# Inverse square roots of all norms as exp(-0.5 ln v): two ScalarE passes in place of a ScalarE square root and a VectorE reciprocal

## The chip, the cores and the metric

The kernel runs as one program on 1 core of one Trainium2 chip. The metric is the device time of one execution in microseconds (us), as the median over several runs. ACT is ScalarE, DVE is VectorE, PE is TensorE with PEld its weight loads, POOL is GpSimd, and SP issues most DMAs.

## The reference: what is computed

One inference step of a two-layer network for 128 context tokens and 512 latent tokens, all in fp32, width 1024. Each layer normalises its input, applies one wide projection and feeds three branches: a long convolution by FFT, a two-direction RWKV-7 time mixing, and a differential attention. The branches are gated, merged, and projected back. Five kinds of norm need an inverse square root:

```python
def _rmsnorm(x, g, eps=NORM_EPS):
    xf = x.astype(F32)
    y = xf * lax.rsqrt(jnp.mean(xf * xf, axis=-1, keepdims=True) + eps)
    return (y * g.astype(F32)).astype(x.dtype)
...
    kk = heads(k * p["rw_kk"].astype(F32))
    kk = kk * lax.rsqrt(jnp.sum(kk * kk, axis=-1, keepdims=True) + 1e-12)
...
    y = ((y - mu) * lax.rsqrt(var + RW_GN_EPS)).reshape(B, L, RW_W)
...
    q = _rmsnorm(q.reshape(B, L, DA_H, 2, DA_DH), p["da_gq"])
    k = _rmsnorm(k.reshape(B, L, DA_H, 2, DA_DH), p["da_gk"])
...
    o = _rmsnorm(o, p["da_gsub"], 1e-5) * (1.0 - lam_init)
```

## The kernel before

Activations lie with channels on the 128 partitions and the 640 tokens (512 latent, 128 context, T = 640) along the free axis. A norm over channels is therefore a matmul of the squares with a matrix of ones: PE leaves the sums in PSUM, already copied to every partition, as a 128x640 tile. ACT turns that tile into a root, DVE inverts it, and DVE multiplies. So each inverse root is a full 128x640 pass on each engine.

The order of work on each engine is written out by hand, engine by engine, and engines wait on named semaphores. The stages of one layer, with the names that the change touches:

- Layer start. PE has summed the squares of x (`sums_ready`). ACT takes the root (line 1275, into `u_x[0]`, signal `rt_ready`), then copies a weight slot to `lora` (line 1284), which also waits for the layer's parameters to land (`par_in`, a DMA that POOL issues once the layer has begun, `x_ready`). DVE inverts (line 1676), waits for `par_in`, makes the modulation columns (line 1681), and multiplies x (line 1690); ACT scales that into `h` (line 1311), and PE's first projection tile waits for each piece of `h`.
- Queries and keys, 8 tiles a layer: `qk_root` (line 1373) on ACT, `normed` (line 1804) on DVE. PE runs projection tiles (`z_tile`, 32 matmuls) in between.
- The attention heads, 4 a layer: `head_root` (line 1444) on ACT and `head_normed` (lines 1874 to 1877) on DVE. On PE the order is tile `wl`, `head_sums(0)` and `(1)`, tile `al`, `head_sums(2)` and `(3)`, then tiles `rk0` and `rr0` of the time mixing. A `head_sums(n)` with n of 2 or more waits for the root two before it (`ort_ready`).
- Time mixing, 4 blocks j a layer. PE: tile `rk`, `norm_sums(j-1)`, tile `rr`, `norm_squares(j-1)`, the sums of k squared (`kk_ss`), tile `rv`, then `low_rank(j, 0)`, which waits for two roots, since it writes over the PSUM banks that they read:

```python
                    wide_mm(4, bones, kksq).then_inc(kk_ss, 1)
                    z_tile(f"rv{j}")
...
                        pe.wait_ge(grt_ready, j)
                    pe.wait_ge(kk_rt, j + 1)
                    low_rank(j, 0)
```

  The two are `norm_root(j-1)` (line 1489, the output norm of the block before) and the root for k (line 1519), back to back on ACT. Ahead of them ACT squares k (line 1515), and that square is what the sums of k wait for.
- Merge. PE runs two tiles of the merge gates and `norm_squares(3)`, then waits for the last `norm_root(3)` (`grt_ready`) before the first branch projection, which reuses that PSUM bank. ACT has a tanh (line 1604) ahead of that root.

A function on ACT needs its table set loaded. The loads are put in by the build, as ACT_TABLE_LOAD ahead of an activation whose function is not in the active set; copies, squares and affine passes need none.

Of the kernel before, what the change touches and what calls it, by code (L numbers as in the profile page):

```python
# [16 lines left out]
ACT = mybir.ActivationFunctionType  # L17
AX = mybir.AxisListType

DEPTH, D, S, P, PAST = 2, 1024, 512, 128, 128  # L20
# [6 lines left out]
DH = 64  # L27
# [74 lines left out]
EPS_NORM, EPS_KK, EPS_GN, EPS_SUB = range(4)  # L102
# [29 lines left out]
def build(nc, A):  # L132

    ctx = ExitStack()
    with ctx:
# [8 lines left out]
        def signal(name):  # L144

            per_layer.append(sem(name))
            return per_layer[-1]
# [25 lines left out]
        def tile(buf, j):  # L173
            return buf[:, j * T:(j + 1) * T]

        def pcol(name, i=0, n=1):
            o = PCOL[name][0] + i
            return par[:, o:o + n]

        def dcol(name, i=0, n=1):  # L180
            o = DCOL[name][0] + i
            return drv[:, o:o + n]
# [5 lines left out]
        def eps(i):  # L188
            return cst[:, CCOL["eps"][0] + i:CCOL["eps"][0] + i + 1]
# [19 lines left out]
        u_x = [sA(T) for _ in range(2)]  # L209
# [24 lines left out]
        rr = [sB(T) for _ in range(2)]  # L234
# [12 lines left out]
        tC = [sC(T) for _ in range(6)]  # L247
# [24 lines left out]
        kksq, kkrt, gth = AKQ[1][:, 0:T], AKQ[1][:, T:2 * T], AKQ[0][:, 0:T]  # L272
# [9 lines left out]
        def wide(b):  # L282
            return ps[:, 512 * b:512 * b + T]
# [15 lines left out]
        def halves64(d):  # L299
            return slice(64 * d, 64 * d + 64), slice(64 - 64 * d, 128 - 64 * d)  # L300
# [67 lines left out]
        def ringslot(i):  # L368
# [31 lines left out]
        sq_ready, sq_used, rt_ready = signal("sq_ready"), signal("sq_used"), signal("rt_ready")  # L400
# [7 lines left out]
        rot_full, qk_done, v_done, kP_ready, rms_full, rms_rt = (signal(n) for n in ("rot_full", "qk_done", "v_done", "kP_ready", "rms_full", "rms_rt"))  # L408
# [5 lines left out]
        osq_ready, oss_full, ort_ready = signal("osq_ready"), signal("oss_full"), signal("ort_ready")  # L414
# [3 lines left out]
        lora_copied, tw_ready, kk_sq, kk_ss, kk_rt, v_ready = (signal(n) for n in (  # L418
            "lora_copied", "tw_ready", "kk_sq", "kk_ss", "kk_rt", "v_ready"))
# [12 lines left out]
        fin_ready, mu_full, mu_sub, gsq_ready, gss_full, grt_ready, yb_ready, AR_ready = (signal(n) for n in (  # L432
            "fin_ready", "mu_full", "mu_sub", "gsq_ready", "gss_full", "grt_ready", "yb_ready", "AR_ready"))
# [809 lines left out]
        def _(act):  # L1243
            step = Steps(act, act_step)
            A_ = nc.scalar.activation
# [24 lines left out]
            for l in range(DEPTH):  # L1270
# [1 line left out]
                act.wait_ge(x_ready, l + 1)  # L1272
                act.sem_inc(begun, 1)
                act.wait_ge(sums_ready, l + 1)
                A_(u_x[0], wide(1), ACT.Sqrt, scale=1.0 / D, bias=eps(EPS_NORM)).then_inc(rt_ready, 1)
                act.wait_ge(par_in, l * 16 + 16)

                def z_full(name):
                    act.wait_ge(w_used, used(l, ("z", name)))
                    return wide(2 * (ZORDER.index(name) % 2))  # L1280
# [36 lines left out]
                def lin(name, dst, w1, b):  # L1317

                    z = z_full(name)
                    A_(dst, z, ACT.Identity, scale=w1, bias=b).then_inc(lin_ready, 1)  # L1320
# [48 lines left out]
                def qk_root(n):  # L1369
                    act.wait_ge(rms_full, n + 1)  # L1370
                    if n >= 2:
                        act.wait_ge(zn_ready, n - 1)
                    A_(rr[n % 2], wide(4), ACT.Sqrt, scale=1.0 / DH, bias=eps(EPS_NORM)).then_inc(rms_rt, 1)  # L1373

                for n in range(2 * JT):
                    z = z_full(("aq", "ak")[n % 2] + str(n // 2))
                    if n >= 2:

                        act.wait_ge(zn_ready, n - 1)
                        act.wait_ge(rms_full, n - 1)  # L1380
                    A_(zc[n % 2], z, ACT.Copy).then_inc(step.next(), 1)
                    A_(sq[n % 2], z, ACT.Square).then_inc(rms_sq, 1)
                    act.wait_ge(rms_sq, n + 1)
                    act.sem_inc(z_free[ZORDER.index(("aq", "ak")[n % 2] + str(n // 2)) % 2], 1)
                    if n >= 1:
                        qk_root(n - 1)
                qk_root(2 * JT - 1)
                for j in range(JT):
                    z = z_full(f"av{j}")
# [50 lines left out]
                def head_root(n):  # L1440
                    act.wait_ge(oss_full, n + 1)
                    if n >= 2:
                        act.wait_ge(onorm_done, n - 1)
                    A_(rr[n % 2], wide(4 + 2 * (n % 2)), ACT.Sqrt, scale=1.0 / (2 * DH), bias=eps(EPS_SUB)).then_inc(ort_ready, 1)

                act.wait_ge(lam_ready, 1)
                A_(dcol("ls", 2, 2), dcol("ls", 0, 2), ACT.Exp).then_inc(lam_exp, 1)
# [13 lines left out]
                def head_square(hd_):  # L1461
                    if hd_ >= 2:
                        act.wait_ge(oss_full, hd_ - 1)
                    A_(sq[hd_ % 2], tile(yc, hd_), ACT.Square).then_inc(osq_ready, 1)
# [3 lines left out]
                head_square(1)  # L1468
                lin("wl", tw, dcol("ommu", 12), 0.0)
                head_root(0)  # L1470
                head_square(2)
                head_root(1)
                head_square(3)
                lin("al", tal, dcol("ommu", 13), 0.0)
                act.wait_ge(tw_lin, 1)
                A_(tw, tw, ACT.Tanh).then_inc(tw_ready, 1)
                head_root(2)
                head_root(3)
                act.wait_ge(ort_ready, HEADS)
                act.sem_inc(act_phase, 1)  # L1480

# [4 lines left out]

                def norm_root(j):
                    act.wait_ge(gss_full, j + 1)
                    A_(tC[2], wide(6), ACT.Sqrt, scale=1.0 / 64, bias=eps(EPS_GN)).then_inc(grt_ready, 1)

                def low_rank_tanh(j, d):
                    act.wait_ge(la_full, 2 * j + d + 1)
# [16 lines left out]
                for j in range(JT):  # L1509
# [6 lines left out]
                    if j >= 1:  # L1516
                        norm_root(j - 1)
                    act.wait_ge(kk_ss, j + 1)
                    A_(kkrt, wide(4), ACT.Sqrt, bias=eps(EPS_KK)).then_inc(kk_rt, 1)
                    if j >= 1:  # L1520

                        act.wait_ge(yb_ready, j)
# [96 lines left out]
        def _(dve):  # L1619
            step = Steps(dve, pre_step)  # L1620
            V = nc.vector
# [13 lines left out]
            step = Steps(dve, dve_step)  # L1635
            for l in range(DEPTH):
# [5 lines left out]
                def link(ins):  # L1642
                    ins.then_inc(step.next(), 1)
                    step.settle()
# [28 lines left out]

                rstd = u_x[0]
                dve.wait_ge(rt_ready, 1)
                link(V.reciprocal(rstd, rstd))  # L1676
                dve.wait_ge(par_in, l * 16 + 16)
                dve.wait_ge(mods_ready, l + 1)
                mod = dcol("mod", 0, 48)
# [67 lines left out]
                for f in range(2):  # L1747
# [23 lines left out]
                    e, o = slice(2 * f * S, (2 * f + 1) * S), slice((2 * f + 1) * S, (2 * f + 2) * S)  # L1771
# [29 lines left out]

                def normed(n):
                    dve.wait_ge(rms_rt, n + 1)
                    link(V.reciprocal(rr[n % 2], rr[n % 2]))  # L1804

                    link(STT(zn[n % 2], zc[n % 2], (dcol("gq8"), pcol("gk"))[n % 2], rr[n % 2], MUL, MUL))
                    dve.sem_inc(zn_ready, 1)

# [20 lines left out]
                for n in range(2 * JT):  # L1829
                    normed(n)  # L1830
                    if n >= 1:
                        rotated(n - 1)
# [38 lines left out]
                    combine(u)  # L1871
                def head_normed(hd_):
                    dve.wait_ge(ort_ready, hd_ + 1)
                    link(V.reciprocal(rr[hd_ % 2], rr[hd_ % 2]))  # L1874
                    link(STT(zn[0], tile(yc, hd_), dcol("gsl"), rr[hd_ % 2], MUL, MUL))
                    dve.sem_inc(onorm_done, 1)
                    link(STT(tile(yc, hd_), zn[0], 0.5, tile(gsb, hd_), MUL, MUL))


                taps("wl", tw, dcol("hmu", 12), dcol("hmu", 12))  # L1880
                dve.sem_inc(tw_lin, 1)
                head_normed(0)
                head_normed(1)
                taps("al", tal, dcol("hmu", 13), dcol("hmu", 13))
                dve.sem_inc(al_ready, 1)
                for hd_ in range(2, HEADS):
                    head_normed(hd_)
# [21 lines left out]

                def normed_heads(j):  # L1910
                    dve.wait_ge(grt_ready, j + 1)
                    link(V.reciprocal(tC[2], tC[2]))
                    link(STT(tC[4], tC[0], pcol("lnw", j), tC[2], MUL, MUL))
                    link(STT(tC[4], tC[4], pcol("lnb", j), tC[3], ADD, ADD))
                    link(STT(tile(yb, j), tC[4], 0.5, gs, MUL, MUL))
                    dve.sem_inc(yb_ready, 1)
# [44 lines left out]
                for j in range(JT):  # L1961
# [5 lines left out]
                    if j >= 1:  # L1967
                        normed_heads(j - 1)
                    dve.wait_ge(kk_rt, j + 1)
                    link(V.reciprocal(kkrt, kkrt))  # L1970
                    link(STT(kkb, k_, pcol("kk", j), kkrt, MUL, MUL))
                    taps(f"rv{j}", v_, dcol("hmu", 8 + j), dcol("hmu", 8 + j))
                    dve.sem_inc(v_ready, 1)
# [5 lines left out]
                    for d in range(2):  # L1979
# [61 lines left out]
                        e, f = halves64(d)  # L2041
# [40 lines left out]
                for n in range(3 * KD):  # L2082
# [11 lines left out]
                    dst = tile(mg, 2 * p + jj)  # L2094
# [182 lines left out]
```

## Time and profile before

| what | value |
|---|---|
| median of 3 runs | 2822.04 us (2815.24 to 2825.49) |
| the profiled execution, first to last instruction | 2826.2 us |
| mean granted clock of TensorE | 0.976 of full speed |
| PE busy | 2653.4 us, 94% |
| DVE busy | 1166.5 us, 41% |
| ACT busy | 623.9 us, 22% |
| chain that ended last | PE 87%, DVE 7%, ACT 2% |

The profiled execution is a run of its own, and the page gives its span and no other time for it. Busy shares are means over stages that differ; what counts for the end is where PE stands still and who ends that.

### The profile page before, as it was taken

How to read it: one execution, taken by the hardware profiler on the slowest of the kernel's cores; microseconds unless marked ns; L12 is line 12 of the kernel's file. 1: busy time of each engine (PE TensorE's matmuls, PEld its weight loads, DVE VectorE, ACT ScalarE, POOL GpSimd, SP SyncE). 2: the span in 40 equal slices, each digit the busy share in tenths (PEclk: the TensorE clock that was granted, in tenths of full speed). 3: DMA queues.
4: the chain of work that ended last, by engine and by line, in shares of the span. 5: the costliest groups of instructions: out<-in, count | busy, mean ns of one | idle time of the engine just before them, and what ended most of it. 6: DMA issues, size and time to landing. Idle time of an engine off the chain costs nothing.

```text
span 2826.2 us, 58242 instructions
## 1 busy us (share of the span) xinstructions
PE 2653.4 (94%) x26080; PEld 1665.9 (59%) x26080; DVE 1166.5 (41%) x1938; ACT 623.9 (22%) x1182; POOL 160.3 (6%) x197
## 2 busy tenths in 40 slices
PE   6999997899999999999999999979999989899999
PEld 3546674466666666555545556645667666665555
DVE  2552726653636363110143537256545554522111
ACT  3111115332323231000021111243323232310000
POOL 0010000010101010000000100000101010100000
PEclk9999999999999999999999999989999999999999
DMA  6111130100000000121441111301000101012212
GB/s 260 51 43 60 46 115 12 38 26 25 26 25 26 25 26 25 60 97 60 150 141 44 49 60 57 108 1 46 19 32 19 34 18 32 19 34 66 97 60 67
DMA packets 40208, 155.13 MB, mean 55 GB/s; under 512 B 4992, under 2 KB 4992, under 8 KB 38944
## 3 DMA queue, kind: packets, MB, share of 16 engines
q1 hardware_dynamic: 35856, 131.09, 14.2%
q0 software_dynamic: 4112, 20.39, 2.0%
q8 instruction: 206, 3.38, 0.5%
q14 instruction: 34, 0.28, 0.0%
HBM read 144.64 MB, written 6.82 MB: 54 GB/s over the span
## 4 chain that ended last, share of the span: by engine, by line
PE 87%; DVE 7%; ACT 2%; issue 2%; DMA 1%; POOL 0%; DVEq 0%; PEld 0%; SPq 0%; ACTq 0%; POOLq 0%
PE ps L556 85%; DVE scr L1852 1%; DVE scr L1874 1%; PE ps L1008 1%; PE ps L842 1%; DVE scr L1997 1%; DMA ring<-in_w 1%; DVE scr L1864 0%; DVE scr L1865 0%; ACT scr L1580 0%; DMA cst<-in_cst 0%; PE ps L980 0%; DVE scr L1676 0%; DVE scr L1985 0%; ACT scr L1320 0%
## 5 line engine op out<-in xcount | busy, mean ns | idle before, releaser
L556 PE MATMUL ps<-h,ring 128*128 128x512 f32 (+1 forms) x4480 | 1264.6, 439 | 15.9 <-ACT h L1311 11.3
L556 PEld LDWEIGHTS ps<-h,ring 128*128 128x128 f32 x4480 | 695.2, 192 | 576.2 <-issue 570.5
L556 PE MATMUL ps<-scr 32*32 32x32 f32 (+9 forms) x17704 | 664.7, 226 | 66.3 <-issue 23.7
L556 PEld LDWEIGHTS ps<-scr 32*32 32x32 f32 (+5 forms) x17704 | 512.5, 122 | 220.6 <-issue 164.0
L2095 DVE SCALAR_TENSOR_TENSOR scr<-scr,ps 128x640 f32<-128x640 f32 x32 | 26.3, 821 | 325.6 <-PE ps L556 325.2
L556 PE MATMUL ps<-scr,ring 128*128 128x512 f32 (+1 forms) x512 | 141.9, 438 | 4.0 <-DVEq L2100 4.0
L556 PE MATMUL ps<-scr,cst 64*64 64x128 f32 (+2 forms) x544 | 115.9, 372 | 9.4 <-ACT scr L1515 9.4
L1604 ACT ACTIVATE scr<-ps 128x640 f32<-128x640 f32 x32 | 22.5, 703 | 434.9 <-PE ps L556 434.9
L556 PEld LDWEIGHTS ps<-scr,ring 128*128 128x128 f32 x512 | 78.6, 192 | 67.0 <-issue 62.6
L2013 DVE COPY_PREDICATED scr<-cst,ps 128x80 f32<-128x80 int32 x128 | 32.2, 251 | 173.8 <-PE ps L556 173.5
L1804 DVE RECIPROCAL scr<-scr 128x640 f32<-128x640 f32 x16 | 66.4, 4153 | 73.6 <-ACT scr L1373 73.6
L1551 ACT ACTIVATE scr<-ps 128x160 f32<-128x160 f32 x192 | 59.4, 325 | 137.6 <-PE ps L556 133.7
L556 PEld LDWEIGHTS ps<-scr,cst 128*128 128x128 f32 (+1 forms) x544 | 60.9, 165 | 47.6 <-issue 46.8
L529 POOL TENSOR_TENSOR scr<-scr,cst 128x640 f32<-128x640 f32 x32 | 52.5, 1659 | 558.8 <-ACT scr L1546 558.8
L1715 DVE SCALAR_TENSOR_TENSOR scr<-ps,drv,scr 128x511 f32<-128x511 f32 x28 | 21.0, 750 | 147.3 <-ACT scr L1320 146.1
L556 PE MATMUL ps<-ya,ring 128*128 128x512 f32 (+1 forms) x256 | 72.4, 442 | 3.9 <-issue 3.9
L2106 DVE SCALAR_TENSOR_TENSOR x<-ps,drv,x 128x512 f32<-128x512 f32 (+1 forms) x32 | 16.2, 546 | 144.4 <-PE ps L556 144.4
L556 PEld LDWEIGHTS ps<-ring,h 128*128 128x128 f32 x640 | 72.4, 192 | 2.9 <-issue 2.9
L556 PE MATMUL ps<-ring,h 128*128 128x128 f32 x640 | 72.4, 275 | 0.0
L1320 ACT ACTIVATE scr<-ps,drv 128x640 f32<-128x640 f32 x28 | 22.2, 793 | 221.8 <-PE ps L556 221.8
L556 PE MATMUL ps<-yb,ring 128*128 128x512 f32 (+1 forms) x256 | 70.5, 434 | 0.0
L556 PE MATMUL ps<-yc,ring 128*128 128x512 f32 (+1 forms) x256 | 70.5, 434 | 0.0
(260 smaller groups left out, 2223.8 us busy)
## 6 DMA issues: line engine op xcount, KB each, us to landing
ring<-in_w SPq DMA_DIRECT2D x240, 512.0 KB, 3.5
x<-in_x SPq DMA_DIRECT2D x1, 2560.0 KB, 16.2
yc<-in_win POOLq DMA_DIRECT2D x2, 1280.0 KB, 9.2
x<-in_x POOLq DMA_DIRECT2D x1, 2560.0 KB, 10.6
out_y<-x POOLq DMA_DIRECT2D x8, 320.0 KB, 6.5
x<-out_y POOLq DMA_DIRECT2D x1, 2560.0 KB, 9.5
out_y<-x SPq DMA_DIRECT2D x8, 320.0 KB, 3.2
scr<-in_inv POOLq DMA_DIRECT2D x2, 1152.0 KB, 5.5
```

Source lines behind the costliest of these rows:

```text
L529: nc.gpsimd.tensor_tensor(q, q, over_chunks(msk[:, 128:256]), ALU.mult).then_inc(masked, 1)
L556: return nc.tensor.matmul(out, lhsT, rhs, start=start, stop=stop)
L842: i = nc.tensor.transpose(wide(6)[:, t * 128:(t + 1) * 128], pd[u % 2][:, t * 128:(t + 1) * 128], ident)
L1008: i = nc.tensor.transpose(wide(b)[:, t * 128:(t + 1) * 128], src[:, t * 128:(t + 1) * 128], ident)
L1551: A_(o, block_bank(hh)[rows, 0:o.shape[1]], ACT.Copy).then_inc(Y_ready, 1)
L1604: A_(tg[n % 2], z, ACT.Tanh, scale=0.5).then_inc(tanh_ready, 1)
L1804: link(V.reciprocal(rr[n % 2], rr[n % 2]))
L1852: V.tensor_reduce(st[:, 0:2], t3(ps[:, 1536 * (u % 2):1536 * (u % 2) + 2 * MAP1], MAP1)[:, :, 0:w], AX.X, ALU.max, negate=True).then_inc(s ...
L1874: link(V.reciprocal(rr[hd_ % 2], rr[hd_ % 2]))
L1997: i = TTn(t3(AKQ[hh], 256)[:, c:c + n, :], t3(ps[:, o:o + 256 * n], 256), msk.unsqueeze(1).to_broadcast([128, n, 256]), MUL)
L2013: link(V.copy_predicated(halves32(of_head(TTc, hh), b, 1 - d), level_mask(b, 1 - d), halves32(block_bank(hh)[:, 0:NT * 32], b, 1 - d)))
L2095: link(STT(dst if b == 0 else tD[jj], gate, 1.0, wide(4 + 2 * jj), ADD, MUL))
```

## The change

Every one of these roots becomes two ACT passes, ln with the scale and epsilon, then exp with a scale of -0.5, which gives the inverse root at once; DVE's reciprocals go. The exp waits for the ln on ACT's own step counter. At the layer start the wait for `par_in` now stands ahead of the root, because the helper is defined behind it. In the heads' stage the tanh of `tw` moves behind the last two roots.

```diff
                 act.wait_ge(sums_ready, l + 1)
-                A_(u_x[0], wide(1), ACT.Sqrt, scale=1.0 / D, bias=eps(EPS_NORM)).then_inc(rt_ready, 1)
                 act.wait_ge(par_in, l * 16 + 16)
+
+                def inverse_root(dst, src, scale, e):
+
+                    A_(dst, src, ACT.Ln, scale=scale, bias=eps(e)).then_inc(step.next(), 1)
+                    step.settle()
+                    return A_(dst, dst, ACT.Exp, scale=-0.5)
+
+                inverse_root(u_x[0], wide(1), 1.0 / D, EPS_NORM).then_inc(rt_ready, 1)
...
-                    A_(rr[n % 2], wide(4), ACT.Sqrt, scale=1.0 / DH, bias=eps(EPS_NORM)).then_inc(rms_rt, 1)
+                    inverse_root(rr[n % 2], wide(4), 1.0 / DH, EPS_NORM).then_inc(rms_rt, 1)
...
                 lin("al", tal, dcol("ommu", 13), 0.0)
+                head_root(2)
+                head_root(3)
                 act.wait_ge(tw_lin, 1)
                 A_(tw, tw, ACT.Tanh).then_inc(tw_ready, 1)
-                head_root(2)
-                head_root(3)
...
-                    A_(tC[2], wide(6), ACT.Sqrt, scale=1.0 / 64, bias=eps(EPS_GN)).then_inc(grt_ready, 1)
+                    inverse_root(tC[2], wide(6), 1.0 / 64, EPS_GN).then_inc(grt_ready, 1)
...
-                    A_(kkrt, wide(4), ACT.Sqrt, bias=eps(EPS_KK)).then_inc(kk_rt, 1)
+                    inverse_root(kkrt, wide(4), 1.0, EPS_KK).then_inc(kk_rt, 1)
...
                 dve.wait_ge(rt_ready, 1)
-                link(V.reciprocal(rstd, rstd))
...
                     dve.wait_ge(grt_ready, j + 1)
-                    link(V.reciprocal(tC[2], tC[2]))
...
                     dve.wait_ge(kk_rt, j + 1)
-                    link(V.reciprocal(kkrt, kkrt))
```

The heads' root and the reciprocals of `normed` and `head_normed` change in the same way.

What this does to ACT's instructions is seen in the built program, here at three places. The first is ACT at the start of a layer, before; the names are those of tensors written and read, and the brackets hold the semaphores that an instruction waits for.

```order
L1253 ACTIVATE scr<-x 128x640 [waits pre_sq_used] x2
L1259 ACTIVATE scr<-ps 128x256 [waits pre_turned,w_used] x2
L1275 ACT_TABLE_LOAD [waits x_ready]
L1275 ACTIVATE scr<-ps,cst 128x640 [waits sums_ready]
L1284 ACTIVATE lora<-ring 128x1024 [waits w_full0,par_in]
L1311 ACTIVATE h<-scr,drv 128x512 [waits xn_ready,mod_done]
```

The same place now:

```order
L1253 ACTIVATE scr<-x 128x640 [waits pre_sq_used] x2
L1259 ACTIVATE scr<-ps 128x256 [waits pre_turned,w_used] x2
L1279 ACT_TABLE_LOAD [waits x_ready,par_in]
L1279 ACTIVATE scr<-ps,cst 128x640 [waits sums_ready]
L1281 ACT_TABLE_LOAD
L1281 ACTIVATE scr<-scr 128x640 [waits act_step]
L1291 ACTIVATE lora<-ring 128x1024 [waits w_full0]
L1318 ACTIVATE h<-scr,drv 128x512 [waits xn_ready,mod_done]
```

The wait for the parameters moved from the copy to the first table load, and a second load stands between ln and exp.

The second place is ACT in the heads' stage, before, from the affine pass of tile `al` to the square of k in block 0.

```order
L1320 ACTIVATE scr<-ps,drv 128x640 [waits w_used]
L1476 ACT_TABLE_LOAD
L1476 ACTIVATE scr<-scr 128x640 [waits tw_lin]
L1444 ACT_TABLE_LOAD [waits onorm_done]
L1444 ACTIVATE scr<-ps,cst 128x640 [waits oss_full]
L1444 ACTIVATE scr<-ps,cst 128x640 [waits onorm_done,oss_full]
L1320 ACTIVATE scr<-ps,drv 128x640 [waits ort_ready,w_used]
L1320 ACTIVATE scr<-ps,drv 128x640 [waits w_used]
L1515 ACTIVATE scr<-scr,par 128x640 [waits k_ready]
```

The same place now:

```order
L1327 ACTIVATE scr<-ps,drv 128x640 [waits w_used]
L1279 ACT_TABLE_LOAD [waits onorm_done]
L1279 ACTIVATE scr<-ps,cst 128x640 [waits oss_full]
L1281 ACT_TABLE_LOAD
L1281 ACTIVATE scr<-scr 128x640 [waits act_step]
L1279 ACT_TABLE_LOAD [waits onorm_done]
L1279 ACTIVATE scr<-ps,cst 128x640 [waits oss_full]
L1281 ACT_TABLE_LOAD
L1281 ACTIVATE scr<-scr 128x640 [waits act_step]
L1485 ACTIVATE scr<-scr 128x640 [waits tw_lin]
L1327 ACTIVATE scr<-ps,drv 128x640 [waits ort_ready,w_used]
L1522 ACTIVATE scr<-scr,par 128x640 [waits k_ready]
```

Two loads became four, and the tanh stands behind the roots, with no load of its own.

The third place is ACT in time-mixing block 1 (blocks 2 and 3 read alike), before, from the square of k to the first tanh of the low-rank products.

```order
L1515 ACTIVATE scr<-scr,par 128x640 [waits k_ready]
L1489 ACT_TABLE_LOAD
L1489 ACTIVATE scr<-ps,cst 128x640 [waits gss_full]
L1519 ACTIVATE scr<-ps,cst 128x640 [waits kk_ss]
L1320 ACTIVATE scr<-ps,drv 128x640 [waits w_used,yb_ready]
L1494 ACT_TABLE_LOAD
L1494 ACTIVATE scr<-ps,drv 128x640 [waits la_full]
```

The same place now:

```order
L1522 ACTIVATE scr<-scr,par 128x640 [waits k_ready]
L1279 ACT_TABLE_LOAD
L1279 ACTIVATE scr<-ps,cst 128x640 [waits gss_full]
L1281 ACT_TABLE_LOAD
L1281 ACTIVATE scr<-scr 128x640 [waits act_step]
L1279 ACT_TABLE_LOAD
L1279 ACTIVATE scr<-ps,cst 128x640 [waits kk_ss]
L1281 ACT_TABLE_LOAD
L1281 ACTIVATE scr<-scr 128x640 [waits act_step]
L1327 ACTIVATE scr<-ps,drv 128x640 [waits w_used,yb_ready]
L1501 ACTIVATE scr<-ps,drv 128x640 [waits la_full]
```

One load and two passes became four loads and four passes ahead of the affine pass, and the load behind it is gone. Over the whole program ACT's table loads go from 35 to 89.

## Rows read from the trace of the kernel before

**Rows 1.** The page: busy time by engine, and the chain that ended last by engine.

```profile
PE 2653.4 (94%) x26080; PEld 1665.9 (59%) x26080; DVE 1166.5 (41%) x1938; ACT 623.9 (22%) x1182; POOL 160.3 (6%) x197
...
PE 87%; DVE 7%; ACT 2%; issue 2%; DMA 1%; POOL 0%; DVEq 0%; PEld 0%; SPq 0%; ACTq 0%; POOLq 0%
```

**Rows 2.** Groups by line and shape, DVE and ACT: busy us, mean ns | idle before.

```profile
L1804 DVE RECIPROCAL scr<-scr 128x640 f32<-128x640 f32 x16 | 66.4, 4153 | 73.6 <-ACT scr L1373 73.6
...
L1373 ACT ACTIVATE scr<-ps,cst 128x640 f32<-128x640 f32 x16 | 12.7, 793 | 21.4 <-PE ps L556 19.4 <-ACT scr L1382 1.7
...
L1489 ACT ACT_TABLE_LOAD x8 | 10.3, 1283 | 0.3
...
L1507 ACT ACTIVATE scr<-scr 128x640 f32<-128x640 f32 x48 | 33.3, 724 | 0.2
```

**Rows 3.** Timeline, start of layer 0: start us, length us, instruction, [idle before].

```profile
46.10 1.28 ACT L1275 ACT_TABLE_LOAD   x1
...
52.41 0.19 DVE L1681 TENSOR_TENSOR drv<-ps,par 128x32 f32<-128x32 f32 x1
```

**Rows 4.** Timeline, start of layer 1.

```profile
1448.79 1.06 ACT L1284 ACTIVATE lora<-ring 128x1024 f32<-128x1024 f32 x1 [4.09 <-DMA par<-in_par]
1448.92 0.19 DVE L1681 TENSOR_TENSOR drv<-ps,par 128x32 f32<-128x32 f32 x1
...
1451.82 10.61 PE L556 MATMUL ps<-h,ring 128*128 128x512 f32 x26 [6.84 <-ACT h L1311]
```

**Rows 5.** Timeline, ACT, the root of the last query or key tile.

```profile
352.73 0.79 ACT L1373 ACTIVATE scr<-ps,cst 128x640 f32<-128x640 f32 x1 [9.69 <-PE ps L556]
```

**Rows 6.** Timeline, heads' stage of layer 0.

```profile
523.42 1.28 ACT L1444 ACT_TABLE_LOAD   x1
...
524.72 0.80 ACT L1444 ACTIVATE scr<-ps,cst 128x640 f32<-128x640 f32 x1
...
533.23 2.33 PE L556 MATMUL ps<-scr,cst 128*128 128x512 f32 x8
...
535.39 17.47 PE L556 MATMUL ps<-h,ring 128*128 128x512 f32 x64
...
552.90 0.80 ACT L1320 ACTIVATE scr<-ps,drv 128x640 f32<-128x640 f32 x1 [7.86 <-PE ps L556]
...
555.73 1.42 PE L556 MATMUL ps<-scr,cst 128*128 128x512 f32 x4 [2.87 <-ACT scr L1515]
```

**Rows 7.** Timeline, time-mixing block 1 of layer 0.

```profile
696.93 0.79 ACT L1320 ACTIVATE scr<-ps,drv 128x640 f32<-128x640 f32 x1 [5.31 <-PE ps L556]
...
698.45 1.28 ACT L1489 ACT_TABLE_LOAD   x1
...
698.58 1.32 PE L556 MATMUL ps<-scr,cst 128*128 128x512 f32 x4 [0.61 <-ACT scr L1515]
...
708.48 2.42 PE L556 MATMUL ps<-scr,lora 64*128 64x512 f32 x8
```

**Rows 8.** Timeline, start of the merge in layer 0.

```profile
1121.17 1.28 ACT L1489 ACT_TABLE_LOAD   x1
1122.47 0.79 ACT L1489 ACTIVATE scr<-ps,cst 128x640 f32<-128x640 f32 x1
...
1123.36 10.57 PE L556 MATMUL ps<-ya,ring 128*128 128x512 f32 x32 [1.95 <-issue]
```

**Rows 9.** Timeline of PE: 32 matmuls behind two gaps.

```profile
556.95 10.44 PE L556 MATMUL ps<-h,ring 128*128 128x512 f32 x32
...
2524.13 8.89 PE L556 MATMUL ps<-ya,ring 128*128 128x512 f32 x32 [1.95 <-issue]
```

**Rows 10.** Windows: length, busy PE PEld DVE ACT POOL, granted clock, DMA share.

```profile
558.00:560.00 2.00, 2.00 (x6) 0.97 (x5) 1.99 (x1) 0.00 (x0) 0.00 (x0) 0.50 0.00 0
...
1123.30:1126.00 2.70, 2.64 (x5) 1.53 (x6) 2.70 (x1) 0.00 (x0) 0.00 (x0) 0.52 0.06 21
```

**Rows 11.** Waits of PE: us in total, times, longest.

```profile
PE ps L556 <- issue: 32.1, 37, 1.9
```

More of the change, by code:

```diff
@@ L1443, in head_root @@
                         act.wait_ge(onorm_done, n - 1)
-                    A_(rr[n % 2], wide(4 + 2 * (n % 2)), ACT.Sqrt, scale=1.0 / (2 * DH), bias=eps(EPS_SUB)).then_inc(ort_ready, 1)
+                    inverse_root(rr[n % 2], wide(4 + 2 * (n % 2)), 1.0 / (2 * DH), EPS_SUB).then_inc(ort_ready, 1)
                 act.wait_ge(lam_ready, 1)
@@ L1803, in normed @@
                     dve.wait_ge(rms_rt, n + 1)
-                    link(V.reciprocal(rr[n % 2], rr[n % 2]))
                     link(STT(zn[n % 2], zc[n % 2], (dcol("gq8"), pcol("gk"))[n % 2], rr[n % 2], MUL, MUL))
@@ L1873, in head_normed @@
                     dve.wait_ge(ort_ready, hd_ + 1)
-                    link(V.reciprocal(rr[hd_ % 2], rr[hd_ % 2]))
                     link(STT(zn[0], tile(yc, hd_), dcol("gsl"), rr[hd_ % 2], MUL, MUL))
```

## The prediction

> **What bounds the kernel now.** I read the page first. PE is busy 94% of the span and holds 87% of the chain that ended last; DVE is busy 41% and ACT 22% [rows 1]. So neither engine that the change touches sets the time by its load. What it moves counts only where PE stands still for a root. I therefore went through the timeline of PE for gaps, and at each gap looked at ACT and DVE to see what came last. Three kinds of gap have a root, or DVE work behind a root, ahead of them: the start of each layer [rows 4], the first block of the time mixing behind the heads [rows 6], and the start of the merge [rows 8]. Everywhere else the roots are done while PE runs a projection tile.
>
> **What the change removes and adds, in busy time.** There are 21 roots a layer, 42 in all: 2 at layer starts, 16 for queries and keys, 8 for heads, 8 for k, 8 output norms. DVE loses 42 reciprocals of 4.153 us [rows 2], 174 us. ACT's root pass of 0.793 becomes a ln pass, taken at the same 0.793 since it too reads PSUM with a bias column, plus an exp from SBUF to SBUF, taken at the 0.724 of the decays' exps [rows 2], about 0.74 with the hop. And it gets 54 more table loads (89 against 35) of 1.283 us [rows 2], 69 us. How much a switch of tables costs the pipeline is read where ACT had nothing to wait for: a load starts at 523.42 and the next pass at 524.72 [rows 6], so 1.30 us a switch. From the first load to the end of exp an inverse root then takes 1.30 + 0.79 + 1.30 + 0.74 = 4.13 us on ACT, where root and reciprocal took 0.79 + 4.15 on two engines, with a load of 1.30 where the table had changed.
>
> The Trainium skill, "ScalarE: Activation LUTs", section on what ACT_TABLE_LOAD costs, puts a switch at 1283 ns for the load and some 1380 ns for a drain, 2.66 us together. The trace has the 1283 and shows no drain. By that figure of the Trainium skill the sum below would come out about 45 us higher, an estimate from that page; the sum here goes by the rows. The same page of the Trainium skill, section on table sets, says that ln and then exp need one load, since one set holds both; the built program has a load ahead of each at every root, so here two are paid. With one, the sum would be about 5 us lower.
>
> **Layer 0, start.** ACT's load starts at 46.10, and DVE's first modulation step, which stands behind the reciprocal, at 52.41 [rows 3]. The parameters landed long before. Now the exp ends at 46.10 + 4.13 = 50.23 and DVE starts its step at 50.28. PE waits for what follows, so **-2.1 us**.
>
> **Layer 1, start.** Here the parameters land late: ACT's copy waits 4.09 us for them and starts at 1448.79; DVE's step, ready then too, starts at 1448.92 [rows 4]. The root and the reciprocal were hidden in that wait. Now ACT may not even load its table before they land, so the whole 4.13 follows: exp ends at 1448.77 + 4.13 = 1452.9, DVE starts at 1452.95, **+4.0 us**. Queued behind on ACT are the copy (1.06 us, over before h is due) and the pieces of h, for which PE already waits 6.84 us. PE at half clock there is no extra loss: the first tile is paced by the arrival of h. Bounds: if the parameters landed before the sums, this would be -2.1 like layer 0; if later, still +4.
>
> **Queries and keys.** ACT stood idle 9.69 us before the root shown [rows 5]; there is one root per projection tile, and 4.13 fits. The multiply comes sooner than with 0.79 + 4.15, and PE has no gap here. Nothing.
>
> **Heads.** On ACT, root 0 starts its load at 523.42 and ends 527.55; square 2 (0.73) to 528.3; root 1 to 532.4; square 3 to 533.1. PE wants square 3 and root 1 for its last `head_sums`, the second half of the eight matmuls that start at 533.23 [rows 6], so at 534.4: 1.3 us to spare. Roots 2 and 3 and the tanh (9.0 us) fit under the two tiles, 17.47 us from 535.39. DVE sheds 4 times 4.15 less what it now waits for ACT, and is done with the heads by about 545, seven microseconds sooner. But of PE's 2.87 us gap at 555.73 only a part was DVE's lateness: ACT's affine pass of `rr0` starts at 552.90, and in block 1, where DVE is early, PE follows that pass's start by 698.58 - 696.93 = 1.65 us [rows 7]. So PE goes on at 554.55 and gains 1.18 us, **-2.4 us over two layers**, of some 25 us that DVE is relieved of. What is late next is ACT's own pass and square.
>
> **Time mixing, blocks 1 to 3, six times.** ACT starts its load at 698.45; two inverse roots back to back end at 698.45 + 2 x 4.13 = 706.7, and PE wants the second one at 708.48 [rows 7]. 1.7 us to spare, where there were some 7. Nothing, but this is the cover that is thinnest: each switch dearer by over 0.4 us would cost six stalls. DVE gets ahead by about 3 us behind its `kkb`, yet PE's next wait is for ACT's tanh of the second low-rank product, which itself waits for PE. Nothing comes of it.
>
> **Merge.** The root's bank is what PE waits for, and nothing hides it: load 1121.17, root 1122.47, PE at 1123.36 after 1.95 us [rows 8]. Now a load and an exp come in between: +1.30 + 0.74, **+4.1 us over two layers**. The tanh load saved later lay in idle time.
>
> **The clock.** Behind the 2.87 us gap the granted clock is 0.50, the 1.2 GHz level, for some microseconds [rows 10], and the next 32 matmuls take 10.44 instead of 8.89 [rows 9]. Behind the two merge gaps of 1.95 us it fell once (10.57, [rows 8, 10]) and not the other time (8.89, [rows 9]). A gap of 1.69 at the heads should more likely not bring it down: -1.55 in each layer, **-3.1**; a gap of 4.0 in the merge should do it in layer 1 as well, **+1.7**. Ends: 0 and -3.1 for the first, 0 and +3.4 for the second. I take these values since the gap of 1.69 is nearest 1.95 from below and 4.0 lies above 2.87.
>
> **Sum.** -2.1 + 4.0 - 2.4 + 4.1 - 3.1 + 1.7 = +2.2 us on the span of 2826.2, so 2828.4 for such an execution. The profiled span lies 4.2 above the median, just above the highest of the runs shown; the same +2.2 on the median gives **2824 us**. All favourable ends together (-2.1 at layer 1, no loss of clock at the merge) give 2822 - 5.6 = 2816; all dear ones (no clock back at the heads, both merges slower) 2822 + 7.0 = 2829. Runs differ by +3 to -7 around their median, and every shift of PE's work may move where the clock falls. That makes 2811 to 2836 for this case.
>
> **Rivals.** (1) A switch costs more than 1.30 when ln and exp alternate, and ACT's chain ends last in blocks 1 to 3. Were each load's 1.283 paid twice, 2.57 us, two roots would end at 698.45 + 4 x 2.57 + 3.06 = 711.8, a stall of 3.4 us, six times 20; root 1 of the heads would end 3.9 late twice, less the 2.4 gained; the merge would pay 9.2 instead of 4.1, layer 1 6.6 instead of 4.0, layer 0 +0.4: about +44 us, **2866, slower**. It decides from 1.7 us a switch. Every load in the trace with work ready behind it speaks against it. The drain in the Trainium skill, "ScalarE: Activation LUTs", would be this case; its 2.66 lies beside 2.57. (2) The relief of DVE by 174 us reaches PE in waits the profile does not name: PE has 32.1 us of idle put down to issue, in 37 places [rows 11]. If half were DVE's lateness, -16 and +2: **2808, faster**. Against it: two of those 37 are the merge's, which are ACT's root, and most others lie among the small matmuls of time mixing, where no reciprocal stands near. (3) ACT slips past one of its thin covers by a little, 1 to 2 us at six blocks and two heads' stages: +8 to +16, **about 2836**, at the edge of slower.
>
> **Chances.** The forecast 0.77, rival 1 0.06, rival 2 0.08, rival 3 0.09. Half a per cent, 14 us, is about what a measurement of this kernel can tell from no change. Faster by more 0.08; within 0.78; slower 0.14, from rival 1 and most of 3. The range 2811 to 2838 leaves out rivals 1 and 2 and a little of the rest.
>
> **What the profile would show.** DVE's busy time near 992 us and ACT's near 725 (31 us of exps and 69 of loads); a gap of PE of 1.7 us where 2.87 stood, 4.0 where 1.95, 10.9 where 6.84; 32 matmuls behind the first in 8.9. Wrong would be: a wait of PE for exp ahead of `low_rank` in blocks 1 to 3; a load followed by idle ACT with its input ready; the parameters of layer 1 landing at another time; or the gaps among the small matmuls shrinking.

## The result, and the profile after

The changed kernel took 2828.88 us (median; 2823.12 to 2837.59), the kernel before, on the same chip, 2823.15 (2815.24 to 2829.01). By the medians it is 5.7 us slower. The ratio, 1.0026 with a 95% interval of 1.0016 to 1.0035, puts it at 7.3 us (4.5 to 9.9). Both are less than half a per cent, and both lie above the 2.2 us that were predicted. The profiled execution spans 2830.5 us, 4.3 more than the one before; its mean granted clock is 0.972 (0.976 before).

The page after, its busy times by engine, answers to [rows 1]:

```profile
span 2830.5 us, 58296 instructions
...
PE 2656.7 (94%) x26080; PEld 1668.6 (59%) x26080; DVE 992.1 (35%) x1896; ACT 725.7 (26%) x1278; POOL 160.7 (6%) x197
```

DVE has lost 174.4 us of work and ACT has gained 101.8, and PE's busy time is 3.3 us longer with the same 26080 matmuls. The ACT groups after, by line and shape (busy us, mean ns of one | idle before), show what the 42 roots now consist of, against [rows 2]:

```profile
L1279 ACT ACT_TABLE_LOAD x42 | 53.9, 1283 | 9.6 <-DMA par<-in_par 6.9 <-ACT scr L1389 1.6
L1281 ACT ACT_TABLE_LOAD x42 | 53.9, 1283 | 0.8
L1279 ACT ACTIVATE scr<-ps,cst 128x640 f32<-128x640 f32 x42 | 33.4, 794 | 11.0 <-PE ps L556 10.5
L1281 ACT ACTIVATE scr<-scr 128x640 f32<-128x640 f32 x42 | 30.9, 737 | 0.5
```

Each ln and each exp has a load of its own, and in front of the 42 exps and their loads ACT is idle for 0.5 and 0.8 us in all. A root is thus four steps without a hole between them, 1.28 + 0.79 + 1.28 + 0.74. The waits of PE (us in total, times, longest), the first of them against [rows 11]:

```profile
PE ps L556 <- issue: 34.5, 36, 4.0
...
PE ps L556 <- ACT h L1318: 12.7, 2, 10.5
...
PE ps L556 <- ACT scr L1522: 7.0, 8, 1.7
```

Before, the longest waits in these three groups were 1.9, 6.8 and 2.9. Now the places. The timeline after at the start of layer 0, against [rows 3]:

```profile
44.92 1.28 ACT L1279 ACT_TABLE_LOAD   x1
...
48.32 0.74 ACT L1281 ACTIVATE scr<-scr 128x640 f32<-128x640 f32 x1
49.09 0.19 DVE L1687 TENSOR_TENSOR drv<-ps,par 128x32 f32<-128x32 f32 x1 [36.98 <-ACT scr L1281]
```

The modulation step starts 4.17 us after the first load, where it took 6.31: 2.14 less. The load itself starts 1.2 earlier than in the profile before, ahead of anything that the change touches. The timeline after at the start of layer 1, against [rows 4]:

```profile
1446.81 1.28 ACT L1279 ACT_TABLE_LOAD   x1 [6.92 <-DMA par<-in_par]
1448.11 0.79 ACT L1279 ACTIVATE scr<-ps,cst 128x640 f32<-128x640 f32 x1
1448.92 1.28 ACT L1281 ACT_TABLE_LOAD   x1
1450.21 0.74 ACT L1281 ACTIVATE scr<-scr 128x640 f32<-128x640 f32 x1
1450.98 0.19 DVE L1687 TENSOR_TENSOR drv<-ps,par 128x32 f32<-128x32 f32 x1 [12.20 <-ACT scr L1281]
1453.87 20.31 PE L556 MATMUL ps<-h,ring 128*128 128x512 f32 x64 [10.48 <-ACT h L1318]
```

ACT now waits 6.92 us for the parameters, and it is the table load, the very first step of the root, that stands there. Then the whole root follows, and PE's gap is 10.48 where it was 6.84. The timeline after in the heads' stage of layer 0, against [rows 6, 9]:

```profile
550.76 0.79 ACT L1327 ACTIVATE scr<-ps,drv 128x640 f32<-128x640 f32 x1 [7.86 <-PE ps L556]
551.45 0.82 ACT L1522 ACTIVATE scr<-scr,par 128x640 f32<-128x640 f32 x1
552.41 1.32 PE L556 MATMUL ps<-scr,cst 128*128 128x512 f32 x4 [1.69 <-ACT scr L1522]
553.57 8.82 PE L556 MATMUL ps<-h,ring 128*128 128x512 f32 x32
```

PE follows the affine pass by 1.65 us, the gap is 1.69 instead of 2.87, and the 32 matmuls behind it take 8.82 instead of 10.44. The timeline after in block 1 of the time mixing, against [rows 7]:

```profile
693.68 1.28 ACT L1279 ACT_TABLE_LOAD   x1
...
701.24 0.74 ACT L1281 ACTIVATE scr<-scr 128x640 f32<-128x640 f32 x1
...
703.71 2.42 PE L556 MATMUL ps<-scr,lora 64*128 64x512 f32 x8
```

Two roots take 8.30 us, the second is done at 701.98, and PE comes for its bank at 703.71 without a wait. The timelines after at the start of the merge, in layer 0 and last in layer 1, against [rows 8, 9]:

```profile
1117.76 1.28 ACT L1279 ACT_TABLE_LOAD   x1
...
1121.16 0.74 ACT L1281 ACTIVATE scr<-scr 128x640 f32<-128x640 f32 x1
1121.99 10.36 PE L556 MATMUL ps<-ya,ring 128*128 128x512 f32 x32 [4.00 <-issue]
...
2525.61 11.68 PE L556 MATMUL ps<-ya,ring 128*128 128x512 f32 x32 [4.00 <-issue]
```

PE goes on 0.09 us after the exp's end; the 4.00 that the profile puts down to issue is ACT's root. The windows after (length, busy PE PEld DVE ACT POOL, granted clock, DMA), behind the heads' gap and behind both merge gaps, against [rows 10]:

```profile
558.00:560.00 2.00, 2.00 (x9) 1.04 (x8) 0.00 (x0) 0.00 (x0) 0.00 (x0) 1.00 0.00 0
...
1122.00:1125.00 3.00, 3.00 (x5) 1.56 (x6) 2.52 (x3) 0.00 (x0) 0.00 (x0) 0.50 0.02 5
...
2526.00:2529.00 3.00, 3.00 (x6) 1.45 (x6) 2.15 (x3) 0.00 (x0) 0.00 (x0) 0.50 0.00 0
```

Behind 1.69 us of standing still the granted clock stays at 1.00 (2.4 GHz). Behind 4.00 it is 0.50 (1.2 GHz), now in both layers.

### The profile page after: what moved, and what is told of

It reads as the page before. It is cut to its first block, busy times and chain, and to the rows that moved or that the text cites. A ratio compares the mean times of both kernels' runs of the same rounds, so it can differ in the third digit from the quotient of the medians.

```text
span 2830.5 us, 58296 instructions
## 1 busy us (share of the span) xinstructions
PE 2656.7 (94%) x26080; PEld 1668.6 (59%) x26080; DVE 992.1 (35%) x1896; ACT 725.7 (26%) x1278; POOL 160.7 (6%) x197
## 4 chain that ended last, share of the span: by engine, by line
PE 89%; DVE 4%; ACT 3%; issue 2%; DMA 1%; POOL 0%; DVEq 0%; PEld 0%; SPq 0%; ACTq 0%; POOLq 0%
PE ps L556 87%; DVE scr L1856 1%; PE ps L1008 1%; PE ps L842 1%; DVE scr L1998 1%; DMA ring<-in_w 0%; DVE scr L1868 0%; DVE scr L1869 0%; ACT scr L1587 0%; DVE scr L1986 0%; DMA cst<-in_cst 0%; PE ps L980 0%; PE ps L937 0%; ACT scr L1327 0%; ACT scr L1435 0%
## 5 line engine op out<-in xcount | busy, mean ns | idle before, releaser
L1553 ACT ACTIVATE scr<-ps 128x1024 f32<-128x1024 f32 (+1 forms) x48 | 42.3, 882 | 107.9 <-PE ps L556 107.9
L1327 ACT ACTIVATE scr<-ps,par 128x640 f32<-128x640 f32 x24 | 21.2, 885 | 181.0 <-PE ps L556 181.0
## 6 DMA issues: line engine op xcount, KB each, us to landing
x<-in_x POOLq DMA_DIRECT2D x1, 2560.0 KB, 10.6
```

The costliest lines, as they stand in the source:

```text
L1553: A_(chunks_of(ABQall, c, n), products(0, 256 * n), ACT.Copy).then_inc(A_read, 1)
```

## The experiments

Ratios are to the kernel before, in runs on the same chip, with 95% intervals; the changed kernel stands at 1.0026. Where a kernel is compared with the changed one, the figure is the difference of two ratios and carries the noise of both, some 4 to 7 us (an estimate from the two intervals). The theory throughout is the prediction's: only PE's gaps count, three of them changed, and the two that grew (layer 1's start and the merge) are paid for by two waits and not by ACT's or DVE's load.

### e1: the wait for the parameters back behind the root

```diff
-                act.wait_ge(par_in, l * 16 + 16)
                 def inverse_root(dst, src, scale, e):
...
                 inverse_root(u_x[0], wide(1), 1.0 / D, EPS_NORM).then_inc(rt_ready, 1)
+                act.wait_ge(par_in, l * 16 + 16)
```

> The changed kernel with the wait for the layer's parameters moved behind the root, as it stood before the change. Theory A (the time goes only where PE stands still for a root): the root of layer 1 is over by some 1446.7 us, under the wait for the parameters, so PE's gap there falls from 10.5 to about 6.8 us and the kernel is 3.6 to 4 us faster than the changed one, about 2 us above the kernel before. Theory B (the dear part is ACT's 100 us of added work at many places): under 1 us of gain.

Measured: 2824.43 us, ratio 1.0005 (0.9995 to 1.0015), 0.0021 or 5.9 us under the changed kernel's. The timeline of this kernel at the start of layer 1:

```profile
1442.52 1.28 ACT L1277 ACT_TABLE_LOAD   x1 [1.15 <-DVEq L2112]
...
1445.92 0.74 ACT L1279 ACTIVATE scr<-scr 128x640 f32<-128x640 f32 x1
...
1448.46 0.19 DVE L1686 TENSOR_TENSOR drv<-ps,par 128x32 f32<-128x32 f32 x1 [8.18 <-DMA par<-in_par]
...
1451.35 20.42 PE L556 MATMUL ps<-h,ring 128*128 128x512 f32 x64 [6.46 <-ACT h L1317]
```

The root is done at 1446.66, 1.8 us before the parameters let DVE go, and PE's gap is back at 6.46. So the place of one wait, and not the dearer root, cost 4.0 us here. The runs gave 5.9, with some 4 us of noise, which agrees with the gap and shows no more.

### e2: PE waits for the root's bank one tile later

The merge's first product (n = 0) goes to another bank than the root reads; only the second (n = 1) needs the wait.

```diff
                             pe.wait_ge(mu_sub, JT)
-                            pe.wait_ge(grt_ready, JT)
...
                             n = 6 * p + 2 * b + jj
+                            if n == 1:
+                                pe.wait_ge(grt_ready, JT)
```

> The changed kernel with PE's wait for the last output norm's root moved from ahead of the first branch projection to ahead of its second half, which alone writes the root's bank. Theory A: the two gaps of 4.0 us at the start of the merge go, and with them the fall of the clock that made 32 matmuls take 10.4 and 11.7 instead of 8.9 us: 8.0 and some 4 us, 12 us faster than the changed kernel, about 6 us faster than the one before. Theory B: the root's lateness comes back as a wait at the second half or further on, and under 4 us are gained.

Measured: 2813.29 us, ratio 0.9969 (0.9956 to 0.9982), 16 us under the changed kernel. The timeline of this kernel at the start of the merge in layer 0, and a window (columns as above) in which the exp runs:

```profile
1117.60 1.25 PE L556 MATMUL ps<-scr,cst 128*128 128x512 f32 x4
1118.68 8.82 PE L556 MATMUL ps<-ya,ring 128*128 128x512 f32 x32
...
1122.01 0.74 ACT L1282 ACTIVATE scr<-scr 128x640 f32<-128x640 f32 x1
```

```profile
1122.00:1126.00 4.00, 4.00 (x15) 2.12 (x15) 2.92 (x4) 0.74 (x1) 0.00 (x0) 1.00 0.00 0
```

PE has no gap, the clock stays at 1.00, and the first 32 matmuls take 8.82. They are the two products, 16 matmuls each, so the second begins about half way, at 1123.0. The exp ends at 1122.75, under the first product and with only some 0.3 us to spare, in both layers. Two gaps of 4.00 and the clock behind them (1.5 and 2.8 us) make 12.3; the 4 us more that the runs gave are no more than their noise.

### e3: both waits moved

> Both of the two moves above in the changed kernel. Theory A: they add up, 16 us faster than the changed kernel, 10 us (0.35%) faster than the one before. Theory B: at most 4 us faster than the changed kernel, so still slower than the one before.

Measured: 2812.29 us, ratio 0.9959 (0.9944 to 0.9974): some 19 us under the changed kernel and 11.6 under the kernel before. The edit is e1's and e2's together.

### e4: the kernel before without its reciprocals

```diff
-                    A_(rr[n % 2], wide(4), ACT.Sqrt, scale=1.0 / DH, bias=eps(EPS_NORM)).then_inc(rms_rt, 1)
+                    A_(rr[n % 2], wide(4), ACT.Sqrt, scale=0.0, bias=eps(EPS_NORM)).then_inc(rms_rt, 1)
...
-                    link(V.reciprocal(rr[n % 2], rr[n % 2]))
```

and so at all five places, 42 reciprocals in all.

> The kernel before with all 42 reciprocals left out and the roots fed with a scale of 0, so that every norm is multiplied by a constant: DVE's relief of 174 us alone, with none of ACT's added work. Theory A: layer 0 starts 4.1 us sooner, layer 1 does not (it waits for its parameters), the heads give 1.2 us a layer and 1.6 of clock, the merge nothing: 9 to 10 us faster than before. Rival 2 (DVE's lateness hides in waits that the profile does not name): 16 us more than that, some 25 us faster, and shorter gaps among the small matmuls of time mixing.

Measured: 2817.39 us, ratio 0.9975 (0.9963 to 0.9988), about 7 us under the kernel before. The waits of PE in this kernel:

```profile
PE ps L556 <- issue: 29.7, 37, 1.9
...
PE ps L556 <- ACT h L1311: 7.1, 2, 6.4
...
PE ps L556 <- ACT scr L1515: 7.0, 8, 1.7
```

All 174 us of DVE's relief, with nothing added to ACT, bring 7 us. The heads' gap falls to the same 1.69 as in the changed kernel, layer 0's start loses its reciprocal, layer 1's and the merge's gaps stay, and the 37 idle places put down to issue lose 2.4 us of 32.1. Rival 2 expected 16 of them, and some 25 us in all, and falls in that size.

### e5: two more table loads in each of blocks 1 to 3

```diff
                     if j >= 1:
                         norm_root(j - 1)
+                        for i in range(2):
+                            A_(dcol("ls", i), ident[:, i:i + 1], (ACT.Sqrt, ACT.Sin)[i])
```

> The changed kernel with two activations on one column (a square root, then a sine) put between the two inverse roots of time-mixing blocks 1 to 3: each brings a table load of 1.28 us, so ACT's chain ahead of the low-rank product is about 3.0 us longer. Theory A: the cover there is 1.7 us, so PE waits 1.3 us in each of six blocks, 8 us slower than the changed kernel, and up to 8 more where the clock falls behind these gaps. If the cover were as wide as the 7 us of before: no change.

Measured: 2843.89 us, ratio 1.0065 (1.0042 to 1.0089), 11 us over the changed kernel. The timeline of this kernel in block 1:

```profile
703.10 1.28 ACT L1526 ACT_TABLE_LOAD   x1
704.39 0.20 ACT L1526 ACTIVATE drv<-cst 128x1 f32<-128x1 f32 x1
704.60 1.28 ACT L1526 ACT_TABLE_LOAD   x1
...
709.50 0.74 ACT L1281 ACTIVATE scr<-scr 128x640 f32<-128x640 f32 x1
710.38 2.40 PE L556 MATMUL ps<-scr,lora 64*128 64x512 f32 x8 [1.34 <-ACT scr L1281]
```

Two switches with two tiny passes lengthen the chain by 3.0 us, the cover of 1.7 is used up, and PE stands still for the rest, 1.34, in all six blocks (8.1 us in its waits). So the cover in these blocks is as thin as was said. From one load's start to the next lie 1.50 us with a pass of 0.20 between: 1.30 a switch.

### e6: the kernel before with e2's move

> The kernel before with the same move of PE's wait for the last output norm's root. Theory A: its two gaps of 1.95 us go and the one fall of the clock behind them, 3.9 and 1.7: 5 to 6 us faster than before. If the move gives something of its own that has nothing to do with these gaps, as much as in the changed kernel, 12 us.

Measured: 2818.73 us, ratio 0.9979 (0.9966 to 0.9992), 5.9 us under the kernel before. PE's gap of 1.95 at the merge can be removed without the change. This is the kernel with which e3 has to be compared.

### e7: the changed kernel with the heads' roots as before

```diff
-                    inverse_root(rr[n % 2], wide(4 + 2 * (n % 2)), 1.0 / (2 * DH), EPS_SUB).then_inc(ort_ready, 1)
+                    A_(rr[n % 2], wide(4 + 2 * (n % 2)), ACT.Sqrt, scale=1.0 / (2 * DH), bias=eps(EPS_SUB)).then_inc(ort_ready, 1)
...
+                    link(V.reciprocal(rr[hd_ % 2], rr[hd_ % 2]))
```

> The changed kernel with the heads' eight roots alone put back to a square root on ACT and a reciprocal on DVE (the tanh of tw stays behind them). Theory A: the heads' gap is 2.9 us again instead of 1.7 and the clock falls behind it: 2.4 and 3.1 lost, 5 us slower than the changed kernel. Rival 3 (ACT slips past its thin cover in this stage): faster than the changed kernel or the same.

Measured: 2836.8 us, ratio 1.0040 (1.0025 to 1.0055), about 4 us over the changed kernel, with an interval of some 5 us either way that holds zero. The timeline of PE in this kernel at the heads' end in layer 0:

```profile
553.97 1.75 PE L556 MATMUL ps<-scr,cst 128*128 128x512 f32 x4 [3.22 <-ACT scr L1522]
555.51 10.10 PE L556 MATMUL ps<-h,ring 128*128 128x512 f32 x32
```

With the reciprocals back the gap is 3.22 (2.86 in layer 1), and the 32 matmuls are slow again (10.10 and 10.45). So the trace shows that the heads' part of the change gains what was said; the times alone do not.

### e8: the changed kernel once more

> A second profile of the changed kernel. In the first, the attention stage of layer 1 took 2.8 us more than in the kernel before, with the same gaps. Theory A: that is where the granted clock happens to fall in an execution, so this profile has other lengths there and the same gaps. If the change did it: the same 2.8 us again.

Measured: 2834.11 us in its single run, span 2832.3, clock 0.973. The gaps are the same (1.69, 4.00, 10.34), and the merge's 32 matmuls take 10.58 and 10.57. What differs is the attention stage, where PE runs small matmuls with short gaps. Windows in it, in layers 0 and 1, first of the changed kernel's profile, then of e8:

```profile
420.00:512.00 92.00, 65.52 (x289) 39.19 (x286) 56.05 (x105) 45.25 (x113) 0.00 (x0) 0.89 0.05 18
1818.00:1913.00 95.00, 70.75 (x308) 41.70 (x308) 56.14 (x105) 43.31 (x108) 0.00 (x0) 0.84 0.05 17
```

```profile
420.00:512.00 92.00, 67.77 (x296) 40.08 (x295) 56.13 (x105) 43.25 (x108) 0.00 (x0) 0.83 0.05 18
1818.00:1913.00 95.00, 70.76 (x324) 42.41 (x324) 56.13 (x105) 43.26 (x108) 0.00 (x0) 0.90 0.09 32
```

From its start to the tile `wl` the stage took 90.97 us in layer 0 and 94.88 in layer 1 in the first profile, and 94.72 in layer 0 in e8, where layer 1 is the short one. Before, it was 91.9 in both. So one program has up to 4 us of scatter here from the spot at which the clock falls, and the 3 us that this stage seems to lose in layer 1 of the profile after need not be the change's. That none of it is, the profiles do not show: the stage took 94.7 us or more in 8 of 20 cases with the new roots, all or most of them (ten profiles, two layers each), and in none of the 8 cases of the kernel before, e4, e6 and e12, where 91.9 is the most.

### e9 and e10: queries and keys, and the time mixing, put back

e9 gives the changed kernel the old roots and reciprocals for queries and keys (`qk_root`, `normed`), e10 those for k and for the output norms of blocks 0 to 2; the last output norm, the merge's, stays new.

> The changed kernel with the 16 roots of queries and keys alone put back to a square root on ACT and a reciprocal on DVE: 28 table loads fewer, 66 us of DVE more. Theory A: both lie under PE's projection tiles, so the time is that of the changed kernel within 3 us, and PE has no wait for a root in that stage in either. Theory B (ACT's added work costs at many places): several us faster than the changed kernel.

> The changed kernel with the 14 roots inside the time mixing alone put back (8 for k, and the output norms of blocks 0 to 2; the last output norm in the merge stays ln and exp). Theory A: their cover of 1.7 us held, so the time is that of the changed kernel within 3 us. Rival 3 (ACT slips past its thin cover): faster than the changed kernel by the stalls that go, some 6 to 16 us.

Measured: e9 2829.56 us, ratio 1.0018 (1.0006 to 1.0031); e10 2829.17, ratio 1.0017 (1.0008 to 1.0026). Both intervals overlap the changed kernel's, and a difference under some 4 us would not show. Of the 42 roots, 16 in the one and 14 in the other can go either way without a difference that these runs can tell; rival 3's 8 to 16 us in the time mixing are not there.

### e11 and e12: e3 and e6 again, side by side

> The changed kernel with both waits moved, on the same chip as the next run, to compare the two ways of taking the inverse root once neither has a gap at the merge or a wait for parameters ahead of the root. Theory A: 7 us faster than the next run, for layer 0 (2), the heads' gap (2.4) and the clock behind it (3).

> The kernel before with PE's wait for the last root moved, on the same chip as the run ahead. Theory A: 5 to 6 us faster than before and 7 slower than the run ahead. If the two ways of taking the root are worth the same: no difference between the two runs.

Measured: e11 2813.37 us, ratio 0.9952 (0.9933 to 0.9971); e12 2819.26, ratio 0.9978 (0.9968 to 0.9989). With both waits in a good place the change is 5.9 us faster by the medians, 7.3 by the ratios. The two intervals overlap by 0.0003, so the sign is likely but not beyond doubt; the first pair, e3 and e6, which ran on two chips, stands 0.0020 or 5.6 us apart in the same sense.

## Why the prediction was right, and where its sizes were off

The forecast, within half a per cent, came so, and so did the mechanism at every gap that it named. Its sum of +2.2 us was too small: the interval, 4.5 to 9.9, leaves it out. That the sign was right is in part luck, since the prediction's own ends were -5.6 and +7.0 us. The range was not fully worked out either: 2816 to 2829, widened by the runs' -7 and +3, gives 2809 to 2832, and the text has 2811 to 2836 in one place and 2838 in another. The measured time lies in all three.

- **The engine loads do not count.** Right, and shown from both sides: e4 takes the whole 174 us off DVE for 7 us, and e9 and e10 move a third of the roots each for nothing that shows. One sign that the prediction had named as wrong did come in small: without the merge's two gaps, the idle time of PE put down to issue fell from 28.2 to 26.5 us, much as in e4. So rival 2 holds for some 2 us, not 16.
- **The price of an inverse root, 4.13 us with 1.30 a switch.** Right: 4.14 in layer 1's start, 4.15 a root in block 1. Rival 1 (2.57 a switch) falls. The drain that the Trainium skill, "ScalarE: Activation LUTs", section on what ACT_TABLE_LOAD costs, adds to each load does not show here: the next pass starts 0.01 to 0.02 us after the load, and e5's two extra switches cost 1.30 each. The measurement decides.
- **Layer 0's start, -2.1.** Measured -2.14, but the layer does not keep it, as is shown below.
- **Layer 1's start, +4.0.** The gap grew by 3.64; the parameters landed some 0.4 us earlier against PE's work than in the profile before. The cause, the wait's new place, is shown by e1.
- **Heads, -1.18 a layer, and -1.55 of clock.** The gap is 1.69 in both layers, as said, and the 32 matmuls behind it are 1.6 to 1.7 us shorter in both. e7, which undoes it, brings both back. The choice that a gap of 1.69 leaves the clock up held in all 20 cases on record (ten profiles, two layers), while behind 2.86 to 3.22 it fell in 7 of 8.
- **Time mixing, nothing.** Right; the cover of 1.7 us was as counted, which e5 shows by using it up.
- **Merge, +2.04 a layer.** Gaps of 4.00 where 1.95 stood, +2.05 each.
- **The clock at the merge, +1.7.** In the profile after it is +2.6: in layer 1 the first 32 matmuls take 11.68 against 8.89, so 2.8, and in layer 0 10.36 against 10.57, so -0.2. In e8 both take about 10.6, which gives +1.7. So the size was right within the scatter.
- **The clock elsewhere, nothing in the sum.** This is the term that was mis-sized. The prediction said that every shift of PE's work may move where the clock falls, and gave it room in the range but no place in the sum. PE's idle time (span less busy time) is 172.8 us before, 173.8 after and 173.0 in e8, so it grew by 1.0 and 0.2 in all. Its busy time is 2653.4, 2656.7 and 2659.3: the same 26080 matmuls take 3.3 and 5.9 us longer, at a mean clock of 0.976, 0.972 and 0.973, where the two clock terms of the sum, as measured, make -0.5 (-3.1 + 2.6).

With the measured sizes the sum is -2.1 + 3.6 - 2.4 + 4.1 - 3.1 + 2.6 = +2.7. The two profiled spans differ by 4.3 and the medians by 5.7. How PE's work shifts along the span shows where the rest lies:

| mark on PE | before | after | shift |
|---|---|---|---|
| sums of k, block 0, layer 0 | 555.73 | 552.41 | -3.3 |
| sums of k, block 1, layer 0 | 698.58 | 693.81 | -4.8 |
| merge, layer 0 | 1123.36 | 1121.99 | -1.4 |
| first tile, layer 1 | 1451.82 | 1453.87 | +2.0 |
| end of attention, layer 1 | 1913.08 | 1917.85 | +4.8 |
| sums of k, block 0, layer 1 | 1955.13 | 1958.72 | +3.6 |
| merge, layer 1 | 2524.13 | 2525.61 | +1.5 |
| last projections, layer 1 | 2751.37 | 2755.65 | +4.3 |

The span after begins with 1.2 us that the change does not touch, as said above. The other shifts that belong to no gap that changed make +2.8, and 2.7 - 1.2 + 2.8 is the 4.3 of the spans:

- From PE's first tile to the start of attention, layer 0 takes 366.5 us before and 368.6 after (369.0 in e8), so +2.1: what the start won is lost again.
- Attention gives -0.9 in layer 0, and +2.8 lies between layer 1's first tile and the end of its attention.
- The time mixing gives +1.4 in layer 0 and -2.6 in layer 1, beside the +0.5 that the merge's gap and the clock behind the heads make in each.

How this comes about is seen in the first of these, most of which stands behind a gap of 2.39 that is the same in both kernels, first before, then after:

```profile
171.99 1.95 PE L556 MATMUL ps<-scr 128*128 128x512 f32 x4 [2.39 <-ACT yc L1350]
169.38 3.59 PE L556 MATMUL ps<-scr 128*128 128x512 f32 x4 [2.39 <-ACT yc L1357]
```

The four matmuls take 1.95 us before and 3.59 after; the granted clock from 170 to 175 us is 1.00 before and 0.73 after. The clock fell here in none of the three profiles with the old start of layer 0 (before, e6, e12) and in nine of the eleven others, e7 and e9 being the exceptions. In e2 and e7 PE leaves this gap at the same 169.9 us, and the clock fell in e2 alone. So these shifts are in part scatter of single executions. How much of the rest of the 5.7 to 7.3 us the change brings by moving PE's work, no run separates; it stays open.

Rival 2 fell with e4 but for some 2 us, and rival 3 with e10 and with the absence of any wait for an exp ahead of `low_rank`.

## What to carry to other kernels

When one engine holds 90% of the span, as PE does here, an edit on the others is worth what it does to that engine's gaps: list the gaps, see for each which step ends last, and price those. Here that gave each gap to within 0.4 us; the clock moved as well, by several microseconds that the gaps do not tell. A helper that moves a semaphore wait ahead of a step, or a bank wait that stands one product too early, can cost more than the operations that were exchanged: moving two waits here turned a change that lost 7.3 us by its ratio into a version 11.6 us faster than the kernel before, of which 5.9 can be had without the change (e6). Judge such a change against the old kernel with the same wait mended (e11 against e12), or the mended wait's gain is credited to it.

## What was not expected of the hardware

- The same program's clock falls at different spots in a stage with short gaps: a mean of 0.89 or 0.83 in the same 92 us of layer 0's attention, with the stage up to 4 us longer, while every large gap is the same to a few hundredths, but for layer 1's start (10.48 and 10.34).
- How slow the 32 matmuls behind a 4.00 us gap are varies from 10.36 to 11.68 us in two profiles, against 8.82 to 8.89 without a fall. Over all profiles the clock fell behind the merge's gap of 4.00 in 14 of 14 cases, behind its gap of 1.95 in 3 of 4 (e4 has two of them), and behind the heads' 1.69 in none of 20.
- The table load that the build puts in can take over a wait that was written for the activation. At the start of a layer the load got the wait for the parameters and stood 6.92 us in it, while the activation kept the wait for the sums; so the wait that the change moved ahead of the root held up the load too.
